# First expert group gathered alone and computed ahead of the other two, and the last gated tiles taken in halves

## The chip, the cores and the metric

The kernel runs on one core of a Trainium2 chip. The metric is device time in microseconds (us): the median of three runs of the kernel before is 731.2 us (730.85 to 732.66). Of one execution there is a profile; its own time was 730.38 us and its span, from the first to the last instruction, 728.4 us.

## The reference

One layer of a hybrid backbone for 384 tokens (128 context, 256 latent), width 1024. First a mixer (pooling and a bidirectional mLSTM), then a mixture of experts, which takes some 480 of the 730 us:

```python
s = sigmoid(h @ w_router)                      # 64 experts, group-limited top 6 per token
gu = einsum("td,edf->tef", h, w_expert_gu)     # (1024, 512) for each expert
act = silu(gu[..., :256]) * gu[..., 256:] * combine[..., None]
routed = einsum("tef,efd->td", act, w_expert_down)         # (256, 1024) for each expert
shared = (silu(gs[..., :256]) * gs[..., 256:]) @ w_shared_down    # gs = h @ w_shared_gu
x = x + gate_f * rmsnorm(routed + shared, g_post_ffn)
```

All is float32. Each expert has 2 MB of gate-and-up weights (`w_gu`) and 1 MB of down weights (`w_dn`); all 64 are read once.

## The kernel before

The code is written engine by engine (SP issues the large DMAs, ACT, DVE, POOL, PE), with semaphores between; the order on each engine is the order in which the code issues.

**Groups.** Only tokens that chose an expert are computed. The experts are ranked by their number of tokens; `plan()` packs two or three of them into a group of 128 slots (blocks of 32 slots, 1 to 3 blocks for an expert). There are 27 groups, and groups are gathered in batches: batch 0 holds groups 0, 1 and 2, each later batch four. Five slots in SBUF hold expert weights (`SLOTS`). The first five experts are fixed (0, 1, 2, 4, 3) and are loaded ahead; every later load waits until the group that used the slot has freed it: SP waits for `gu_used` (given at half and at the end of a group's gate-and-up products, `gate_up`, L2365) before it issues the next `w_gu` into the slot (L766, L772, L777), and for `dn_used` (end of the down products, L2373) before `w_dn` (L800, and L782 for slot 3, whose `w_dn` holds the shared expert's down weights until `sh_down(2)` is done).

**Gather.** `gather(b, c)` (L2258) makes chunk c (of 8) of the gathered and transposed tokens of batch b: six products, of three token tiles by two parts `h_hi`, `h_lo` (float32r), each with a 128x128 stationary tile and the one-hot matrix of the batch as moving operand, 384 columns for batch 0 and 512 for the others. Two PSUM banks alternate; ACT copies a finished chunk to `hgT` (`hgT_evac`, L1099).

**A group** on PE: the gate-and-up products of the group (32 or 64 instructions, which two or four at a time share the array; about 7 us), then outputs of the group before (`combine`, L2337), transposition of the activations (L2246, after ACT's `sil`, L1104, and DVE's `act`, L1748), pieces of the next batch's gather, the down products (L2373, 3.6 us), and at some groups the `slots` products (L2324), which find each slot's token and weight. DVE turns these into `idx` and `wsl` (`tokens_of`, L1670 and L1673).

**The start of the expert part**, in PE's order: the ranking of the experts, with `sh_down(0)` (down products of the shared expert, first token tile) between; `transposes(2, act_s)`, `sh_down(1)`; a wait for `oh_ready` (the one-hot matrices of groups 0, 1 and 2 from DVE, L1606); chunks 0 and 1 of the gather, `transposes(3, act_s)`, chunks 2 to 7; the slots products of batch 0; then group 0, in which `sh_down(2)` stands after the gate-and-up products. ACT and DVE follow the same order (`f_first(1)`, L1079, copies the result of `sh_down(1)`).

**The closing.** The total of each token tile i lies in PSUM in halves of 512 columns, n = 0 and 1, bank `TOTAL_BANK[2*i+n]`. After the last group's down products PE adds the last outputs, half 0 of the three tiles and then half 1 (L2488), and signals `total_done` for each tile with half 1. DVE multiplies a whole tile by its gate row (`gated`, L1852, 128x1024), ACT then takes the tile's squares (`squares`, L1161), and DVE `result` (L1860) makes x, which SP writes out.

Of the kernel before, what the change touches and what calls it, by code (L numbers as in the profile page):

```python
# [14 lines left out]
P = 128  # L15
D = 1024
NC = D // P
T_CTX, T_LAT = 128, 256
T = T_CTX + T_LAT
NT = T // P  # L20
# [197 lines left out]
def build_layer(nc, t_in, t_out):  # L218
    with ExitStack() as ctx:
# [247 lines left out]
        tw_ready, fhi_ready, flo_ready = sem("tw_ready"), sem("fhi_ready"), sem("flo_ready")  # L467
# [383 lines left out]
        def _(a):  # L851
# [231 lines left out]
            f_first(0)  # L1083
            actT_evac(2, actT_s)
            sh_silu(2)
            f_first(1)


            def hgT_evac(b, c):
# [24 lines left out]
                a.wait_ge(dn_used[s_last], loads + dn_base(s_last))  # L1114
                a.activation(y_hi[:, 512:1024], bank(source + 1), ACT.Copy).then_inc(yhi_ready, 1)

            for c in range(2):
                hgT_evac(0, c)
            actT_evac(3, actT_s)
            for c in range(2, NC):  # L1120
                hgT_evac(0, c)
            a.wait_ge(gate_out, 32)
            def group(k):

                s_last, loads = load_wait(USES[k][-1])
                chunks = chunks_of(k)
                gate(k, s_last, loads)
                actT_evac(k + (NT + 1), actT)
                for b, c in chunks:
                    hgT_evac(b, c)  # L1130
                if k < GROUPS - 1:
                    y_high(s_last, loads)
                else:
                    y_high_halves(s_last, loads)

            def group_closing(k):

# [30 lines left out]
            with a.If(n_pairs < 1):  # L1168
                a.wait_ge(f_added, FIRST_ADDED)
                for c in range(5):  # L1170
                    a.activation(f_hi[:, c, :], f_acc[:, c // 2, 512 * (c % 2):512 * (c % 2 + 1)], ACT.Copy)\
                        .then_inc(fhi_ready, 1)
                for k in range(LAST, GROUPS):
                    group_closing(k)
                own.link(a.activation(sum_sq2[:, 0:1], eps, ACT.Sqrt))
                for i in range(NT):
                    a.wait_ge(gated_ready, i + 1)
                    squares(i, bank(TOTAL_BANK[2 * i], 0, 1024))
            with a.Else():
                own.count = branch_count  # L1180
# [20 lines left out]
        def _(v):  # L1201
# [415 lines left out]

            owners = {}

            def first_onehot(j, columns, last=False):  # L1620

                for column in columns:
                    r, first, n = PLAN[j][column]
                    e = r if r < FIXED else v.value_load(table_r[0:1, r:r + 1], min_val=0, max_val=NE - 1)
                    owners[j, column] = e
                    ins = rows_of(e, onehot[0][:, :, P * j:P * j + P], BLOCK * first, BLOCK * n)
                    if last and column == columns[-1]:
                        ins.then_inc(oh_ready, 1)
                    else:
                        own.add(ins)  # L1630

            def first_weights():

                for (j, column), e in owners.items():
                    ins = weights_of(e, token_w[:, 0, j, :, :], column)
                    if (j, column) == (2, 2):
                        ins.then_inc(tw_ready, 1)
                    else:
                        own.add(ins)

# [46 lines left out]
            HALVES = [(0, CAP), (CAP, P)]  # L1687

            v.wait_ge(x_saved, 16)
            first_onehot(0, (0, 1))  # L1690
            v.wait_ge(rank_done, 1)
            ranks_of = bank(3, 4 * NE, 5 * NE)
            own.link(v.scalar_tensor_tensor(ranked[:, :], ranks_of[0:NE, :], const[0:NE, C_INDEX:C_INDEX + 1],
# [9 lines left out]
            first_onehot(2, (1, 2), last=True)  # L1703
            sh_a(2)
            own.wait()
            own.link(v.tensor_copy(comb2[:, :, :, 0], comb[:, :, :]))
# [7 lines left out]
            own.link(v.tensor_scalar(part[:, :], ranks_of, float(FIXED), -float(BLOCK), ALU.is_lt, ALU.mult))  # L1714
            own.link(v.scalar_tensor_tensor(alloc[:, :], alloc[:, :], float(CAP), part[:, :], ALU.add, ALU.add))
            own.link(v.tensor_tensor(part[:, :], counts, alloc[:, :], ALU.subtract))
            for g in range(3):
                tokens_of(3, g, g, parts_of(g))
            make_onehot(1, 0)
            v.wait_ge(gate_out, 32)  # L1720
            v.wait_ge(iota_ready, NT)

# [132 lines left out]
            def result(i):  # L1855
                v.wait_ge(fsq, i + 1)
                v.wait_ge(gated_ready, i + 1)
                own.link(v.reciprocal(rstd[:, i:i + 1], sum_sq[:, i:i + 1]))
                for cols in [slice(0, D)] if i < NT - 1 else [slice(0, 512), slice(512, D)]:
                    v.scalar_tensor_tensor(x[:, i, cols], last_t[i][:, cols], rstd[:, i:i + 1], x[:, i, cols],  # L1860
                                           ALU.mult, ALU.add).then_inc(y_out, 1)

            def closing(sources):
                v.wait_ge(gate_rows_in, 32)
                gated(0, sources[0])
                gated(1, sources[1])
                gated(2, sources[2])
                v.wait_ge(x_back, 16 * NT)
                result(0)
                result(1)  # L1870
                result(2)

            branch_count = own.count
            n_pairs = v.value_load(table_e[0:1, N_TAB:N_TAB + 1], min_val=0, max_val=OVER_PAIRS)
            with v.If(n_pairs < 1):
                own.link(v.tensor_copy(ident_f[:, :], ident))
                for c in range(5):
                    cols = slice(512 * (c % 2), 512 * (c % 2 + 1))
                    v.wait_ge(fhi_ready, c + 1)
                    v.tensor_tensor(f_lo[:, c // 2, cols], f_acc[:, c // 2, cols], f_hi[:, c, :].bitcast(F32), ALU.subtract)\  # L1880
                        .then_inc(flo_ready, 1)
                for k in range(LAST, GROUPS):
                    group_closing(k)
                low_y_halves(Y_CLOSING)
                closing(TOTAL_BANK[0::2])
            with v.Else():
                own.count = branch_count
                for k in range(LAST, GROUPS):
# [78 lines left out]
        def _(t):  # L1967
# [338 lines left out]
            t.wait_ge(order_item_ready, 1)  # L2306
            t.matmul(bank(3, 5 * NE, 6 * NE), ones[0:NE, :], diag_s[:, :], start=True, stop=True).then_inc(order_done, 1)
            transposes(2, act_s)
            sh_down(1)
            t.wait_ge(hi_ready, NT)  # L2310
            t.wait_ge(lo_ready, NT)
            t.wait_ge(oh_ready, 1)
            t.wait_ge(a_ready, 2)
            gather(0, 0)
            gather(0, 1)
            transposes(3, act_s)
            for c in range(2, NC):
                gather(0, c)

            def slots(rows, weights, j, owners):  # L2320

# [75 lines left out]
                down_part(0, 1, tiles, False, target).then_inc(first_half_done, 1)  # L2397
                down_part(1, 1, tiles, True, target)

            t.wait_ge(tw_ready, 1)  # L2400
            t.wait_ge(ident_ready, NT)
            batch_slots(0)

            def combines(k):

                for c in range(6 if k else 0):
# [12 lines left out]
            def group_gate_up(k, cs=range(NC), target=GATE):  # L2419

                b, j = BATCH_OF[k]
                uses, tiles = weights_of(k)
                if 0 in cs:
                    t.wait_ge(hgT_ready, NC * (b + 1))
                full = 3 * NC // 4 if k == GROUPS - 1 else NC // 2
                if k == GROUPS - 1 and NC // 2 in cs:
                    t.wait_ge(gu_third, 16 * len(uses))
                gate_up(tiles, lambda c: hgT[:, unit[b][c, j], :], uses,
                        [full if halved(n) else 0 for n in USES[k]], cs, target)

            def group(k):

                uses, tiles = weights_of(k)
                b, j = BATCH_OF[k]
                group_gate_up(k)
# [12 lines left out]

                def piece(n):
                    if n < len(pieces):  # L2450
                        gather(*pieces[n])

                some_outputs(2)
                piece(0)
                if k == 0:
                    sh_down(2)
                transposes(k + (NT + 1), act)
                piece(1)
                some_outputs(2)
                piece(2)  # L2460
                some_outputs(1)
                piece(3)
                some_outputs(1)
                if k < GROUPS - 1:
                    down(k, tiles, uses)
                else:
                    down_last(k, tiles, uses, Y, lambda: None)
                if k == OVER_STEP + 1:
# [40 lines left out]
            def closing_groups():  # L2509
# [38 lines left out]
                for n in range(2):  # L2548
# [3 lines left out]
                    t.wait_ge(y_ready, GROUPS + n)  # L2552
                    for i in range(NT):
                        ins = total_part(2 * i + n, k % 2, y_lo, True)
                        if n:
                            ins.then_inc(total_done, 1)

            assert len(BATCHES[NB - 1]) == BATCH
            for k in range(LAST):
# [102 lines left out]
```

## Time and profile before

| | |
|---|---|
| median of 3 runs | 731.2 us |
| profiled execution | 730.38 us, span 728.4 us |
| PE, DVE, ACT, POOL busy | 683.9, 388.8, 193.3, 85.3 us |
| granted TensorE clock, mean | 0.989 |
| DMA | 259.14 MB, 356 GB/s over the span |
| DMA in the expert part | 423 GB/s from 375 to 710 us |

The expert part runs from about 242 us to 712 us, the closing from there to the end. A row of the timeline gives start and duration of an instruction, or of several of one kind merged (xcount). Matmuls overlap, so the step from one start to the next, not the duration, is what one costs in a stream; a duration of PE contains some 0.17 us of latency.

### The profile page before, as it was taken

What the parts mean: (1) busy time and instruction counts of PE and PEld (TensorE: products, weight loads), DVE (VectorE), ACT (ScalarE), POOL (GpSimd) and SP (SyncE); (2) the same over time, 40 slices, a digit from 0 to 9 for tenths busy, and PEclk for the clock granted to TensorE, in tenths of its full rate; (3) what the DMA queues carried; (4) which work ended last, traced back from release to release, by engine and by line L of the source; (5) the groups of instructions that cost most, each with busy time, mean ns of one, the idle gap of its engine ahead of it and who ended that gap; (6) DMA issues with size and microseconds to landing.
All of it is one profiled execution on the core that took longest, in us unless ns stands there. A gap on an engine that the chain in (4) does not pass through costs nothing.

```text
span 728.4 us, 11392 instructions
## 1 busy us (share of the span) xinstructions
PE 683.9 (94%) x4209; PEld 399.2 (55%) x4209; DVE 388.8 (53%) x1000; ACT 193.3 (27%) x327; POOL 85.3 (12%) x52
## 2 busy tenths in 40 slices
PE   1799999989999999999999999999999999998993
PEld 1689888768856645544444544454445445444431
DVE  3388999695295544454444434454445436442114
ACT  3244334473373311211111111111111121130113
POOL 2445553513201000000000000000000000000000
PEclk9899999999999999999999999999999999999997
DMA  9999866815489469999999999999999999999994
GB/s 323 373 348 331 263 232 232 287 61 173 146 327 422 204 238 420 423 426 422 404 384 425 425 422 424 422 425 424 425 425 425 428 421 427 422 426 423 420 408 176
DMA packets 51012, 259.14 MB, mean 356 GB/s; under 512 B 6704, under 2 KB 9312, under 8 KB 32904
## 3 DMA queue, kind: packets, MB, share of 16 engines
q1 hardware_dynamic: 46816, 252.50, 86.1%
q0 software_dynamic: 1584, 4.90, 2.0%
q10 hardware_dynamic: 2552, 0.98, 0.5%
q8 instruction: 35, 0.57, 0.3%
q14 instruction: 25, 0.20, 0.1%
HBM read 254.64 MB, written 3.71 MB: 355 GB/s over the span
## 4 chain that ended last, share of the span: by engine, by line
PE 71%; DMA 12%; DVE 9%; SPq 4%; issue 2%; ACT 1%; POOL 0%; DVEq 0%; ACTq 0%
PE psum L2365 22%; PE psum L2373 10%; PE psum L2258 9%; PE psum L2337 8%; DMA w_gu<-in_w_expert_gu 7%; PE psum L598 4%; DVE psum L1303 4%; PE psum L600 4%; PE psum L599 4%; PE psum L2239 3%; DMA w_gu<-in_w_ada 3%; DMA w_dn<-in_w_expert_down 2%; SPq L794 1%; PE psum L1980 1%; PE psum L2324 1%
## 5 line engine op out<-in xcount | busy, mean ns | idle before, releaser
L2365 PE MATMUL psum<-w_gu,hgT 128*32 128x512 f32 (+1 forms) x1280 | 191.4, 594 | 2.6 <-DMA w_gu<-in_w_expert_gu 2.6
L2365 PEld LDWEIGHTS psum<-w_gu,hgT 128*32 128x32 f32 (+1 forms) x1280 | 57.7, 119 | 128.0 <-issue 127.9
L1770 DVE TENSOR_TENSOR f_acc<-f_acc,psum 128x512 f32<-128x512 f32 x132 | 86.6, 684 | 43.4 <-PE psum L2337 43.4
L2373 PE MATMUL psum<-w_dn,actT 128*32 128x512 f32 (+1 forms) x640 | 98.7, 596 | 1.4 <-DMA w_dn<-in_w_expert_down 0.9
L1748 DVE SCALAR_TENSOR_TENSOR act<-sil,wsl,psum 128x256 f32<-128x256 f32 x27 | 18.4, 681 | 127.9 <-ACT sil L1104 118.7
L583 POOL TENSOR_TENSOR w_lo<-w_gu,w_hi 128x2048 fp32r<-128x2048 f32 x13 | 59.8, 4600 | 73.8 <-ACT w_hi L874 73.8
L2258 PE MATMUL psum<-onehot,h_lo 128*128 128x512 f32 (+1 forms) x168 | 66.6, 396 | 0.0
L2258 PE MATMUL psum<-onehot,h_hi 128*128 128x512 f32 (+1 forms) x168 | 65.0, 387 | 0.6 <-DVE onehot L1606 0.6
L1754 DVE TENSOR_TENSOR y_lo<-psum,y_hi 128x1024 fp32r<-128x1024 f32 x26 | 31.8, 1223 | 51.2 <-ACT y_hi L1108 51.2
L2373 PEld LDWEIGHTS psum<-w_dn,actT 128*32 128x32 f32 (+1 forms) x640 | 27.0, 119 | 58.5 <-issue 57.7
L1104 ACT ACTIVATE sil<-psum 128x256 f32<-128x256 f32 x27 | 10.4, 384 | 173.8 <-PE psum L2365 173.8
L2337 PE MATMUL psum<-y_hi,onehotT 128*128 128x512 f32 x132 | 54.4, 412 | 0.0
L2337 PE MATMUL psum<-y_lo,onehotT 128*128 128x512 f32 x132 | 51.7, 392 | 0.0
L1108 ACT ACTIVATE y_hi<-psum 128x1024 fp32r<-128x1024 f32 x26 | 26.6, 1024 | 94.5 <-PE psum L2373 94.5
L1099 ACT ACTIVATE hgT<-psum 128x512 f32<-128x512 f32 (+1 forms) x56 | 32.6, 582 | 61.9 <-PE psum L2258 61.9
L1303 DVE SCALAR_TENSOR_TENSOR psum<-w_gu,scT,psum 128x512 f32<-128x512 f32 x72 | 48.1, 749 | 0.0
L598 PE MATMUL psum<-w_hi,tT_hi 128*128 128x512 f32 x120 | 47.4, 395 | 0.1
L600 PE MATMUL psum<-w_hi,tT_lo 128*128 128x512 f32 x120 | 46.8, 390 | 0.0
L599 PE MATMUL psum<-w_lo,tT_hi 128*128 128x512 f32 x120 | 46.7, 389 | 0.0
L874 ACT ACTIVATE w_hi<-w_gu 128x2048 fp32r<-128x2048 f32 x14 | 26.8, 1914 | 57.9 <-DMA w_gu<-in_w_in 25.4
L1606 DVE TENSOR_SCALAR onehot<-const,posm 128x64 fp32r<-128x64 f32 (+2 forms) x192 | 36.0, 245 | 3.6 <-issue 3.4
L2337 PEld LDWEIGHTS psum<-y_hi,onehotT 128*128 128x128 f32 x132 | 24.7, 187 | 23.2 <-issue 18.1
(317 smaller groups left out, 859.5 us busy)
## 6 DMA issues: line engine op xcount, KB each, us to landing
w_gu<-in_w_expert_gu SPq DMA_DIRECT2D x49, 2048.0 KB, 17.7
w_dn<-in_w_expert_down SPq DMA_DIRECT2D x61, 1024.0 KB, 15.5
w_gu<-in_w_expert_gu SPq DMA_DIRECT2D x27, 1024.0 KB, 15.4
w_gu<-in_w_ada SPq DMA_DIRECT2D x12, 2048.0 KB, 13.5
w_gu<-in_w_in SPq DMA_DIRECT2D x4, 2048.0 KB, 12.8
w_gu<-in_w_out SPq DMA_DIRECT2D x2, 2048.0 KB, 10.1
bc<-mod_rows POOLq DMA_DIRECT2D x6, 512.0 KB, 7.5
w_gu<-in_w_expert_gu SPq DMA_DIRECT2D x6, 512.0 KB, 20.4
```

The lines of the kernel that those rows point to most:

```text
L583: engine.tensor_tensor(w_lo[s][:, cs, :], w_gu[s][:, cs, :], w_hi[half][:, :, :].bitcast(F32), ALU.subtract)\
L598: t.matmul(out, lhs[0], rhs[0], start=start, stop=False)
L599: t.matmul(out, lhs[0], rhs[1], start=False, stop=False)
L600: return t.matmul(out, lhs[1], rhs[0], start=False, stop=stop)
L1099: a.activation(dst, src, ACT.Copy).then_inc(hgT_ready, 1)
L1303: ins = v.scalar_tensor_tensor(out, w, k, part, ALU.mult, ALU.add)
L1606: ins = v.tensor_scalar(dst, iota[:, 0:width], posm[:, i, bass.ds(e, 1)], None, ALU.is_equal)
L1770: v.tensor_tensor(dst, dst, bank(5 + n), ALU.add).then_inc(f_added, 1)
L2258: ins = t.matmul(bank(c % 2, 0, width), part[:, i, c, :], onehot[b % 2][:, i, 0:width], start=(n == 0), stop=(n == 2 * NT - 1))
L2337: ins = t.matmul(bank(5 + n), onehotT[par][:, i, :], part[:, 512 * n:512 * (n + 1)], start=(part is y_hi), stop=(part is y_lo))
L2365: ins = t.matmul(bank(target)[rows, :], column(c)[:, rows], w_gu[s][:, c, :], start=(c == 0), stop=(c == NC - 1), tile_position=(0, rows.s ...
L2373: ins = t.matmul(bank(target + n)[rows, :], actT[:, j, rows], w_dn[s][:, j, 512 * n:512 * (n + 1)], start=(j == 0), stop=(j == 1), tile_po ...
```

## The change

At the start of the expert part PE no longer gathers three groups at once. `sh_down(1)`, `transposes(3)` and the slots products are moved behind the first group's gate-and-up products; group 0 is gathered alone (`first_gather`, 128 moving columns), and groups 1 and 2 later (`next_gather`, 256 moving columns): chunks 0 and 1 before `sh_down(2)`, chunks 2 to 7 behind the down products of group 0. ACT's copies are split in the same manner, with `f_first(1)`, `actT_evac(3)` moved into group 0. The one wait for `oh_ready` before the gather becomes one for the one-hot matrix of group 0 alone (`first_ready` 1); `oh_ready` and the token weights (`first_ready` 2, before `tw_ready`) are waited for after the gate-and-up products. On DVE `make_onehot(1, 0)` moves ahead of the `tokens_of` of batch 0. In the closing `total_done` is given for each half of each tile, DVE gates six halves in the order in which PE completes them, and ACT's squares of tile i wait for the fourth, fifth and sixth of them. (The other branch, with overflow rows, keeps whole tiles; it doesn't run with these inputs.)

```diff
 # ACT
-            f_first(1)                      # behind sh_silu(2)
-            for c in range(2):
-                hgT_evac(0, c)
-            actT_evac(3, actT_s)
-            for c in range(2, NC):
-                hgT_evac(0, c)
+            def first_evac(c):
+                a.wait_ge(g0_done, c + 1)
+                a.activation(hgT[:, c, :], bank(c % 2, 0, P), ACT.Copy).then_inc(g0_ready, 1)
+            def next_evac(c):
+                a.wait_ge(hgT_done, c + 1)
+                a.activation(hgT[:, :, :].rearrange("p (g c) q -> p c g q", c=NC)[:, c, 1:3, :],
+                             bank(c % 2, 0, 2 * P).rearrange("p (g q) -> p g q", q=P), ACT.Copy).then_inc(hgT_ready, 1)
+            for c in range(NC):
+                first_evac(c)
             a.wait_ge(gate_out, 32)
             def group(k):
                 gate(k, s_last, loads)
+                if k == 0:
+                    f_first(1)
+                    actT_evac(3, actT_s)
+                    for c in range(2):
+                        next_evac(c)
                 actT_evac(k + (NT + 1), actT)
...
                 y_high(s_last, loads)
+                if k == 0:
+                    for c in range(2, NC):
+                        next_evac(c)
...
                 for i in range(NT):
-                    a.wait_ge(gated_ready, i + 1)
+                    a.wait_ge(gated_ready, NT + i + 1)
                     squares(i, bank(TOTAL_BANK[2 * i], 0, 1024))
 # DVE
-            first_onehot(0, (0, 1))
+            first_onehot(0, (0, 1), last=first_ready)
...
+            make_onehot(1, 0)
             for g in range(3):
                 tokens_of(3, g, g, parts_of(g))
-            make_onehot(1, 0)
...
+            def gated_half(i, n):
+                v.wait_ge(total_done, NT * n + i + 1)
+                cols = slice(512 * n, 512 * (n + 1))
+                v.tensor_tensor(last_t[i][:, cols], bank(TOTAL_BANK[2 * i + n]), gate_rows[min(i, 1)][:, cols], ALU.mult)\
+                    .then_inc(gated_ready, 1)
+            def closing_by_halves():
+                v.wait_ge(gate_rows_in, 32)
+                for n in range(2):
+                    for i in range(NT):
+                        gated_half(i, n)
+                v.wait_ge(x_back, 16 * NT)
+                for i in range(NT):
+                    result(i, NT + i + 1)
 # PE
             transposes(2, act_s)
-            sh_down(1)
+            def first_gather(c):
+                if c >= 2:
+                    t.wait_ge(g0_ready, c - 1)
+                for n, (i, part) in enumerate(EVERY):
+                    ins = t.matmul(bank(c % 2, 0, P), part[:, i, c, :], onehot[0][:, i, 0:P],
+                                   start=(n == 0), stop=(n == 2 * NT - 1))
+                ins.then_inc(g0_done, 1)
+            # next_gather(c): the same with hgT_ready, bank(c % 2, 0, 2 * P), onehot[0][:, i, P:3 * P], hgT_done
             t.wait_ge(hi_ready, NT)
             t.wait_ge(lo_ready, NT)
-            t.wait_ge(oh_ready, 1)
+            t.wait_ge(first_ready, 1)
             t.wait_ge(a_ready, 2)
-            gather(0, 0)
-            gather(0, 1)
-            transposes(3, act_s)
-            for c in range(2, NC):
-                gather(0, c)
+            for c in range(NC):
+                first_gather(c)
-            t.wait_ge(tw_ready, 1)
-            t.wait_ge(ident_ready, NT)
-            batch_slots(0)
...
             def group(k):               # group_gate_up(0) waits for g0_ready, NC
                 group_gate_up(k)
...
+                if k == 0:
+                    t.wait_ge(oh_ready, 1)
+                    t.wait_ge(first_ready, 2)
+                    t.wait_ge(ident_ready, NT)
+                    t.wait_ge(actT_ready, 2)
+                    batch_slots(0)
+                    sh_down(1)
+                    t.wait_ge(wsl_ready, 3)
+                    transposes(3, act_s)
+                    for c in range(2):
+                        next_gather(c)
+                    sh_down(2)
                 some_outputs(2)
                 piece(0)
-                if k == 0:
-                    sh_down(2)
                 transposes(k + (NT + 1), act)
...
                     down(k, tiles, uses)
+                if k == 0:
+                    for c in range(2, NC):
+                        next_gather(c)
...
                         ins = total_part(2 * i + n, k % 2, y_lo, True)
-                        if n:
-                            ins.then_inc(total_done, 1)
+                        ins.then_inc(total_done, 1)
```

## Rows read from the trace of the kernel before

**Rows 1.** Stretches: length, busy by engine, clock, DMA share and GB/s (last).
```profile
245.00:262.50 17.50, 16.88 (x88) 11.95 (x88) 7.08 (x45) 5.40 (x11) 0.00 (x0) 1.00 0.06 18
262.50:352.50 90.00, 89.53 (x504) 43.33 (x502) 44.17 (x151) 15.91 (x27) 0.00 (x0) 1.00 1.01 420
352.50:357.50 5.00, 5.00 (x25) 3.25 (x22) 2.13 (x4) 1.36 (x3) 0.00 (x0) 1.00 0.95 341
...
375.00:710.00 335.00, 332.23 (x1991) 155.24 (x1993) 145.12 (x371) 58.13 (x98) 0.00 (x0) 1.00 1.01 423
```
**Rows 2.** Waits of PE from 560 us on: total, times, longest.
```profile
PE psum L2365 <- DMA w_gu<-in_w_expert_gu: 2.6, 3, 2.1
PE psum L2373 <- DMA w_dn<-in_w_expert_down: 0.9, 1, 0.9
```
**Rows 3.** Issues of weight loads on SP: start, issue time, count.
```profile
261.15 4.26 SPq L777 DMA_DIRECT2D w_gu<-in_w_expert_gu  x4
268.06 0.34 SPq L782 DMA_DIRECT2D w_dn<-in_w_expert_down  x1
272.53 1.50 SPq L800 DMA_DIRECT2D w_dn<-in_w_expert_down  x2
276.34 4.56 SPq L777 DMA_DIRECT2D w_gu<-in_w_expert_gu  x6
...
354.11 0.86 SPq L772 DMA_DIRECT2D w_gu<-in_w_expert_gu  x2
```
**Rows 4.** PE's timeline around group 0, gather rows between left out.
```profile
242.45 0.44 PE L2246 MATMUL psum<-const,act_s 128*128 128x128 f32 x2
243.36 3.70 PE L2270 MATMUL psum<-w_dn,actT_s 128*128 128x512 f32 x8 [0.47 <-ACT actT_s L1072]
247.68 0.42 PE L2258 MATMUL psum<-onehot,h_hi 128*128 128x384 f32 x1 [0.62 <-DVE onehot L1606]
...
256.31 1.06 PE L2324 MATMUL psum<-token_w,onehot 128*128 128x6 f32 x9
257.31 7.09 PE L2365 MATMUL psum<-w_gu,hgT 128*64 128x512 f32 x32
264.32 3.70 PE L2270 MATMUL psum<-w_dn,actT_s 128*128 128x512 f32 x8
267.86 0.38 PE L2246 MATMUL psum<-const,act 128*128 128x128 f32 x2
268.72 3.65 PE L2373 MATMUL psum<-w_dn,actT 128*64 128x512 f32 x16 [0.47 <-ACT actT L1072]
272.30 7.07 PE L2365 MATMUL psum<-w_gu,hgT 128*32 128x512 f32 x64
```
**Rows 5.** Gather of batch 1, 512 columns: two successive products.
```profile
281.03 0.39 PE L2258 MATMUL psum<-onehot,h_lo 128*128 128x512 f32 x1
281.26 0.40 PE L2258 MATMUL psum<-onehot,h_hi 128*128 128x512 f32 x1
```
**Rows 6.** Closing, in time: PE, DVE, ACT.
```profile
714.65 0.86 PE L2488 MATMUL psum<-y_lo,onehotT 128*128 128x512 f32 x3
714.65 0.69 DVE L1761 TENSOR_TENSOR y_lo<-psum,y_hi 128x512 fp32r<-128x512 f32 x1 [0.22 <-ACT y_hi L1115]
716.05 0.86 PE L2488 MATMUL psum<-y_lo,onehotT 128*128 128x512 f32 x3
716.55 1.23 DVE L1852 TENSOR_TENSOR last_t<-psum,gate_ctx 128x1024 f32<-128x1024 f32 x1 [1.21 <-PE psum L2488]
717.69 2.34 DVE L1852 TENSOR_TENSOR last_t<-psum,gate_lat 128x1024 f32<-128x1024 f32 x2
717.87 1.02 ACT L1161 ACTIVATE last_sq<-psum 128x1024 f32<-128x1024 f32 x1 [1.73 <-DVE last_t L1852]
719.02 0.30 ACT L1162 ACTIVATE small<-small 128x1 f32<-128x1 f32 x1
719.96 0.15 DVE L1858 RECIPROCAL small<-small 128x1 f32<-128x1 f32 x1
```

More of the change, by code:

```diff
@@ L466, in build_layer @@
         f_done, f_added = sem("f_done"), sem("f_added")
-        tw_ready, fhi_ready, flo_ready = sem("tw_ready"), sem("fhi_ready"), sem("flo_ready")
+        g0_done, g0_ready = sem("g0_done"), sem("g0_ready")
+        first_ready, fhi_ready, flo_ready = sem("first_ready"), sem("fhi_ready"), sem("flo_ready")
         oh_ready, slots_done, wsl_ready = sem("oh_ready"), sem("slots_done"), sem("wsl_ready")
@@ L1618, in _, with first_onehot @@
             owners = {}
-            def first_onehot(j, columns, last=False):
+            def first_onehot(j, columns, last=None):
                 for column in columns:
@@ L1626, in first_onehot @@
                     ins = rows_of(e, onehot[0][:, :, P * j:P * j + P], BLOCK * first, BLOCK * n)
-                    if last and column == columns[-1]:
-                        ins.then_inc(oh_ready, 1)
+                    if last is not None and column == columns[-1]:
+                        ins.then_inc(last, 1)
                     else:
@@ L1636, in first_weights @@
                     if (j, column) == (2, 2):
-                        ins.then_inc(tw_ready, 1)
+                        ins.then_inc(first_ready, 1)
                     else:
@@ L1702, in _ @@
             first_onehot(1, (1, 2))
-            first_onehot(2, (1, 2), last=True)
+            first_onehot(2, (1, 2), last=oh_ready)
             sh_a(2)
@@ L1853, in gated, with result @@
                                 gate_rows[min(i, 1)][:, :], ALU.mult).then_inc(gated_ready, 1)
-            def result(i):
+            def gated_half(i, n):
[3 more added lines that the diff above has]
+                    .then_inc(gated_ready, 1)
+            def result(i, made):
                 v.wait_ge(fsq, i + 1)
-                v.wait_ge(gated_ready, i + 1)
+                v.wait_ge(gated_ready, made)
                 own.link(v.reciprocal(rstd[:, i:i + 1], sum_sq[:, i:i + 1]))
@@ L1864, in closing @@
                 v.wait_ge(gate_rows_in, 32)
-                gated(0, sources[0])
-                gated(1, sources[1])
-                gated(2, sources[2])
+                for i in range(NT):
+                    gated(i, sources[i])
                 v.wait_ge(x_back, 16 * NT)
-                result(0)
-                result(1)
-                result(2)
+                for i in range(NT):
+                    result(i, i + 1)
+            def closing_by_halves():
+                v.wait_ge(gate_rows_in, 32)
+                for n in range(2):
+                    for i in range(NT):
+                        gated_half(i, n)
+                v.wait_ge(x_back, 16 * NT)
+                for i in range(NT):
+                    result(i, NT + i + 1)
             branch_count = own.count
@@ L1884, in _ @@
                 low_y_halves(Y_CLOSING)
-                closing(TOTAL_BANK[0::2])
+                closing_by_halves()
             with v.Else():
@@ L2308, in _, with next_gather @@
             transposes(2, act_s)
-            sh_down(1)
+            def first_gather(c):
[5 more added lines that the diff above has]
+                ins.then_inc(g0_done, 1)
+            def next_gather(c):
+                if c >= 2:
+                    t.wait_ge(hgT_ready, c - 1)
+                for n, (i, part) in enumerate(EVERY):
+                    ins = t.matmul(bank(c % 2, 0, 2 * P), part[:, i, c, :], onehot[0][:, i, P:3 * P],
+                                   start=(n == 0), stop=(n == 2 * NT - 1))
+                ins.then_inc(hgT_done, 1)
             t.wait_ge(hi_ready, NT)
             t.wait_ge(lo_ready, NT)
-            t.wait_ge(oh_ready, 1)
+            t.wait_ge(first_ready, 1)
             t.wait_ge(a_ready, 2)
-            gather(0, 0)
-            gather(0, 1)
-            transposes(3, act_s)
-            for c in range(2, NC):
-                gather(0, c)
+            for c in range(NC):
+                first_gather(c)
             def slots(rows, weights, j, owners):
@@ L2422, in group_gate_up @@
                 uses, tiles = weights_of(k)
-                if 0 in cs:
+                if k == 0:
+                    t.wait_ge(g0_ready, NC)
+                elif 0 in cs:
                     t.wait_ge(hgT_ready, NC * (b + 1))
@@ L2467, in group @@
                     down_last(k, tiles, uses, Y, lambda: None)
+                if k == 0:
+                    for c in range(2, NC):
+                        next_gather(c)
                 if k == OVER_STEP + 1:
```

## Prediction

> **What bounds the kernel now.** I read the 40 slices of the page first, then the busy time by stretches, then PE's waits, then the SP queue's issues against PE's timeline, and last the closing. The stretches [rows 1] show two resources that are both full in the expert part: PE is busy 89.53 of 90 us and 332.23 of 335, and the DMA engines carry 420 to 423 GB/s with a busy share of 1.01. Only two stretches of DMA stand out. From 245.0 to 262.5 it carries 18 GB/s: the five preloaded slots are full, and nothing may be loaded until group 0's products free one. From 352.5 to 357.5 it carries 341 GB/s. Which of the two sets the time? Up to 560 us PE waits for no expert weights at all; after that it waits 2.6 us in three places for gate-and-up weights and 0.9 us once for down weights, all late [rows 2]. So in the first half PE sets the pace. The last group's down products, at about 712 us, wait for the last load, so the end is set by the load stream. That stream has run without a hole since the one at 355 us, and it restarted there with an issue at 354.11 us [rows 3], which waited for a slot that PE freed. The time is therefore: the moment at which PE frees slots up to 354 us and a little beyond, then a fixed volume at 423 GB/s, then the closing.
>
> **The first group alone.** I take the stretch from 242.45 us (`transposes(2)`) to 272.30 us (group 1's gate-and-up products), 29.85 us, and set it up anew from the rows [rows 4]. In a stream, the step between starts is the cost. Before: `sh_down` costs 3.54 us (264.32 to 267.86), group 0's gate-and-up 7.01, its down products 3.58, nine slots products 1.00 (0.111 us each), two transpositions 0.14, the 48 gather products of 384 columns (256.31 - 247.68 - 0.14) / 48 = 0.177 us each. A hand-over PE to ACT and back (transposition, ACT's copy of 256 columns, next product) takes 0.86 to 0.91 us from start to start, so 0.72 to 0.77 of waiting.
>
> The gather is now 48 products of 128 columns and 48 of 256, in place of 48 of 384. No row shows either width in float32r. From below: 512 columns step by 0.23 us (281.03 to 281.26) [rows 5] and 384 by 0.177, so 0.055 for each 128 columns; this line gives 0.12 for 256 and 0.066 for 128. From above: the 128 columns can't be dearer than at the float32 rate, where 8 instructions (4 products) of 512 columns take 3.54 us, so 0.22 us for 128 columns; the 256 columns not dearer than 384 are, 0.177. The nearest row for the narrow one is the slots product: it too has a new 128x128 float32r stationary tile for each product, streams only 6 columns, and steps by 0.111 us. So a new stationary tile costs 0.11 us, whatever streams behind it. I take 0.11 for 128 columns and 0.12 for 256: 5.3 + 5.76 = 11.1 us, against 8.5 before.
>
> The Trainium skill has a rule that speaks against this split: TensorE: Matmul & The Clock Gate, section "LDWEIGHTS (loading the stationary operand)", gives a weight load the time of its columns at 1.2 GHz, whatever is multiplied. By its figure 128 columns are an estimated 107 ns, and the trace's 0.111 agrees. By that rule alone the two gathers would be 96 x 0.107 = 10.3 us, and the sum below 0.8 us less.
>
> The new stretch: transpositions 0.14; first gather 5.3; wait for ACT's last copy 0.7; gate-and-up 7.01; slots 1.0; `sh_down(1)` 3.54; `transposes(3)` 0.14; two chunks 1.44; `sh_down(2)` 3.54; transposition of group 0 and its hand-over 0.86; down 3.58; six chunks 4.32, with 0.1 at chunk 4, which waits for a copy that ACT makes only after `y_hi`; wait for the last copy 0.7. Sum 32.4 us, which is **2.5 us more** than before. The edits that cost nothing have cover: `sh_down(1)` keeps its 3.54 us but loses its hand-over (0.77) and the 0.62 for `onehot` in front of the gather [rows 4], and the two new waits on a last copy (0.7 each) replace these. The wait for `wsl_ready` before `transposes(3)` lies behind `sh_down(1)`: DVE needs 1.7 us for the tokens and has 3.5; without that cover it would cost 1.8. `f_first(1)` and the copy for `sh_down(2)` finish on ACT while the two chunks run; queued behind them are the copies of these chunks, which nobody needs before chunk 4. `make_onehot(1, 0)` (1.2 us of DVE) moves into time in which DVE sits idle for the slots. ACT's and DVE's waits for `gate_out` come earlier in their order, but those writes were issued near 225 us. Bounds of the stretch: with 0.066 for 128 columns 0.4 us more than before, with hand-overs of 0.9 and 0.177 for the 256 columns 5.6 more, with 0.22 for 128 columns 7.8 more.
>
> **What the loads make of it.** The gate-and-up products of group 0 start at 242.45 + 6.1 = 248.6, which is 8.7 us earlier, and free the first half slots at about 252.4 (before: issue at 261.15 [rows 3], 3.84 after their start). Those four loads (4 MB at 423 GB/s, 10 us) are done 9 us earlier. But the next releases are tied to later PE work: slot 3's down weights behind `sh_down(2)` (265.4, before 268.06), group 0's down weights at 269.9 (before 272.53), and group 1's six half loads at 276.34 + 2.5 = 278.8. Between them the queue runs dry again and again: 4 MB end at 264, 1 MB runs 267 to 270, 2 MB 272 to 277, and the next begin near 281. Before, the same 13 MB ran without a hole from 263 to 295; now they end at 281 + 14.8 = 296. The head start of 9 us is gone within group 1. From there on PE, which never waits in this stretch, is 2.5 us late with every release, also with the one at 354.11, where the queue was already empty. The last load lands 2.5 us later, at 714.4, and PE's 3.5 us of waits stay, since both streams move alike.
>
> **The closing by halves** [rows 6]. DVE can start half 0 of tile 0 when its own `y_lo` ends at 715.3 and PE's first half-0 product, started at 714.65, is done. A 512-column operation from PSUM takes 0.69 (the `y_lo` row) and steps by some 0.6, half of the 1.15 of a whole tile (716.55 to 717.69 is 1.14). Six halves: 715.3 to 719.0, against 720.03 before. ACT's first squares wait for the fourth half, done near 717.8; they started at 717.87 before, so they don't move. `fsq` comes at 719.02 + 0.30 = 719.32. The first reciprocal stood at 719.96 because DVE was gating until then; it now stands at 719.35. The three results follow in a row on DVE, so the end moves by **-0.6 us** (bounds: 0, if ACT's chain is slower than this, to -1.1, if it were not there).
>
> **Sum.** +2.5 - 0.6 = +1.9 us. For the profiled execution 730.38 gives 732.3; the median of the runs, 0.8 above that execution, 731.2 gives **733.1 us**, that is 0.26% slower. A measurement of this kernel can tell about 0.3% (2.2 us) from no change, so this counts just as within it.
>
> **Rivals.**
> A. *Narrow products at the float32 rate.* If a float32r product of 128 columns costs 0.22 us, the first gather is 10.6 us, 5.3 more: 738.4 us. It decides from 0.117 us per product on, where the total passes +2.2. Against it: the slots products with 6 columns show no slow rate; for it: 6 columns would hide such a rate under the 0.11, and the kernel nowhere else streams fewer than 256 float32r columns at length.
> B. *The head start carries.* If the load stream kept some of its 8.7 us, the end would be PE's: 2.5 later, less the 3.5 us of waits [rows 2], less 0.6: 729.6 us. For it: the hole from 245 to 262.5 is the only large one. Against it: 341 GB/s at 355 us says that the stream is emptied by PE's releases, which then erase any lead.
> C. *Narrow products cost their columns.* At 0.066 us the stretch is 0.4 us longer and the total is 731.0. The same page of the Trainium skill, section "Back-to-back issue gap", gives a sustained 81 ns for 128 columns; by that figure, an estimate, the first gather is 3.9 us and the total 731.7. Against it stands the 0.111 of the slots row.
> D. *Another cover fails*, such as ACT's queue holding back `sh_down(2)`: up to 1 us, 734.
>
> **Chances.** Forecast 0.65 (the sum is good to about 0.8 us: 0.42 of it below the bound of 2.2 us, 0.23 above), A 0.13 (slower), B 0.09 (0.05 within, 0.04 faster), C 0.07 (0.06 within, 0.01 faster), D 0.06 (0.04 slower, 0.02 within). Within 0.3%: 0.42 + 0.05 + 0.06 + 0.02 = 0.55. Slower: 0.23 + 0.13 + 0.04 = 0.40. Faster: 0.05. The range reaches A's price above and B's below: 729.8 to 738.4; the forecast's own is 732.3 to 734.2.
>
> **What would show it.** Gate-and-up of group 0 starting at 248.6 and of group 1 at 274.8; a step of 0.11 us for the 128-column products and 0.12 for the 256-column ones; DMA holes before 281 us and again near 357; the last down weights at 714.4; the first reciprocal right behind the first `fsq`, no longer 0.65 us later. If group 1 starts at 274.8 and yet the last load lands before 712.5, the argument on the load stream is wrong; if the 128-column products step by 0.2, A is right; if group 1 starts before 273, the stretch was mis-summed.

## The result, and the profile after

The changed kernel takes 732.34 us (median of 13 runs) against 731.2 us before: ratio 1.0027, 95% interval 1.0015 to 1.0039. The ratio says 0.27% slower, the two medians alone 0.16%; both lie inside the 0.3% within which the prediction did not tell a change from none. The forecast was 733.1 us, 0.26%. The profiled execution took 732.18 us, its span is 730.2 us.

PE's timeline of the changed kernel around group 0; the products of the two gathers are left out but for the first ones of each:

```profile
242.96 0.44 PE L2273 MATMUL psum<-const,act_s 128*128 128x128 f32 x2
243.15 0.30 PE L2342 MATMUL psum<-onehot,h_hi 128*128 128x128 f32 x1
...
244.07 0.27 PE L2342 MATMUL psum<-onehot,h_hi 128*128 128x128 f32 x1
244.18 0.28 PE L2342 MATMUL psum<-onehot,h_lo 128*128 128x128 f32 x1
...
249.07 7.09 PE L2407 MATMUL psum<-w_gu,hgT 128*64 128x512 f32 x32 [0.37 <-ACT hgT L1119]
256.08 1.17 PE L2366 MATMUL psum<-token_w,onehot 128*128 128x6 f32 x9
257.11 3.68 PE L2297 MATMUL psum<-w_dn,actT_s 128*128 128x512 f32 x8
...
261.32 0.28 PE L2351 MATMUL psum<-onehot,h_hi 128*128 128x256 f32 x1
261.44 0.28 PE L2351 MATMUL psum<-onehot,h_lo 128*128 128x256 f32 x1
...
262.25 3.60 PE L2297 MATMUL psum<-w_dn,actT_s 128*128 128x512 f32 x8
...
266.54 3.65 PE L2415 MATMUL psum<-w_dn,actT 128*64 128x512 f32 x16 [0.47 <-ACT actT L1073]
...
275.23 3.21 PE L2407 MATMUL psum<-w_gu,hgT 128*32 128x512 f32 x28 [0.47 <-ACT hgT L1123]
```

To be seen: the 128-column products step by 0.11 us and the 256-column ones by 0.12, and the stretch from the transposition to group 1 is 32.27 us where it was 29.85 [rows 4]. Group 0 starts 8.2 us earlier, group 1 2.9 us later; 0.5 of that the profiled execution brought with it from the stage before.

The stretches of the changed kernel (the last two columns are DMA share and GB/s), which answer to [rows 1]:

```profile
245.00:262.50 17.50, 17.13 (x98) 10.17 (x97) 8.55 (x50) 3.95 (x12) 0.00 (x0) 1.00 0.61 241
262.50:352.50 90.00, 89.05 (x516) 46.07 (x516) 43.13 (x147) 18.06 (x33) 0.00 (x0) 1.00 0.92 374
375.00:710.00 335.00, 332.88 (x1992) 156.09 (x1990) 147.11 (x374) 58.73 (x99) 0.00 (x0) 1.00 1.01 423
...
264.00:281.00 17.00, 16.05 (x115) 8.14 (x117) 6.03 (x23) 3.60 (x8) 0.00 (x0) 1.00 0.60 209
281.00:295.00 14.00, 14.00 (x89) 8.35 (x78) 6.76 (x20) 3.29 (x7) 0.00 (x0) 1.00 1.00 418
```

The load engines start earlier (241 instead of 18 GB/s up to 262.5 us) and are then fed at half rate up to 281 us, as the forecast said: the bytes that had come early are missing later. The SP issues say when (they answer to [rows 3]):

```profile
252.91 4.26 SPq L778 DMA_DIRECT2D w_gu<-in_w_expert_gu  x4
265.88 0.34 SPq L783 DMA_DIRECT2D w_dn<-in_w_expert_down  x1
270.36 1.41 SPq L801 DMA_DIRECT2D w_dn<-in_w_expert_down  x2
279.05 4.79 SPq L778 DMA_DIRECT2D w_gu<-in_w_expert_gu  x6
...
357.03 0.86 SPq L773 DMA_DIRECT2D w_gu<-in_w_expert_gu  x2
```

PE's waits for weights (to compare with [rows 2]) are 2.0 and 0.9 us:

```profile
PE psum L2407 <- DMA w_gu<-in_w_expert_gu: 2.0, 2, 1.6
PE psum L2415 <- DMA w_dn<-in_w_expert_down: 0.9, 1, 0.9
```

and the closing, which answers to [rows 6], runs from the start of the last pass of the last group's down products (714.38; before 711.99) to the end in 15.8 us instead of 16.4:

```profile
714.38 1.92 PE L2415 MATMUL psum<-w_dn,actT 128*32 128x512 f32 x16 [0.86 <-DMA w_dn<-in_w_expert_down]
717.04 0.85 PE L2541 MATMUL psum<-y_lo,onehotT 128*128 128x512 f32 x3
717.65 0.68 DVE L1872 TENSOR_TENSOR last_t<-psum,gate_ctx 128x512 f32<-128x512 f32 x1
720.04 1.27 DVE L1872 TENSOR_TENSOR last_t<-psum,gate_lat 128x512 f32<-128x512 f32 x2
721.37 0.29 ACT L1176 ACTIVATE small<-small 128x1 f32<-128x1 f32 x1
721.75 0.16 DVE L1878 RECIPROCAL small<-small 128x1 f32<-128x1 f32 x1 [0.43 <-issue]
```

The last tile's gating now ends at 721.31, near the first root (721.66), and the reciprocal follows it at 721.75; before, the reciprocal stood 0.64 us behind its root.

### The profile page after: what moved, and what is told of

It reads as the page before. It is cut to its first block, busy times and chain, and to the rows that moved or that the text cites. A ratio compares the mean times of both kernels' runs of the same rounds, so it can differ in the third digit from the quotient of the medians.

```text
span 730.2 us, 11500 instructions
## 1 busy us (share of the span) xinstructions
PE 689.2 (94%) x4257; PEld 403.9 (55%) x4257; DVE 388.7 (53%) x1003; ACT 194.6 (27%) x335; POOL 85.3 (12%) x52
## 4 chain that ended last, share of the span: by engine, by line
PE 81%; DMA 8%; SPq 4%; DVE 4%; issue 1%; ACT 1%; POOL 0%; DVEq 0%; ACTq 0%
PE psum L2407 23%; PE psum L2415 11%; PE psum L2285 9%; PE psum L2379 9%; PE psum L599 5%; PE psum L601 5%; PE psum L600 5%; DMA w_gu<-in_w_expert_gu 4%; PE psum L2266 3%; DMA w_gu<-in_w_ada 2%; DMA w_dn<-in_w_expert_down 2%; SPq L795 1%; PE psum L2366 1%; PE psum L2007 1%; PE psum L2297 1%
## 5 line engine op out<-in xcount | busy, mean ns | idle before, releaser
L2285 PE MATMUL psum<-onehot,h_lo 128*128 128x512 f32 x144 | 58.6, 407 | 0.0
L2285 PE MATMUL psum<-onehot,h_hi 128*128 128x512 f32 x144 | 56.8, 395 | 0.0
L1099 ACT ACTIVATE hgT<-psum 128x512 f32<-128x512 f32 x48 | 28.7, 597 | 56.8 <-PE psum L2285 56.8
```

Source lines behind the costliest of these rows:

```text
L2285: ins = t.matmul(bank(c % 2, 0, width), part[:, i, c, :], onehot[b % 2][:, i, 0:width], start=(n == 0), stop=(n == 2 * NT - 1))
```

## Experiments

Two measures are used. The ratio is of device times against the kernel before on the same chip. L is read from each profile: the time from `transposes(2)` (242.45 us in the profile before) to the start of the last pass of the last group's down products (711.99), which leaves out the first 240 us, where profiled executions differ by up to 3.5 us. Before, L is 469.54 us; after, 471.42. Two kernels that are alike up to that point for all that matters (e1 and e6) have 469.10 and 469.28, so L is good to some 0.4 us.

The traces also keep, for each load, the times at which its sixteen parts completed. There are as many DMA engines, and each part is taken here as the share of one engine; no row names the engine. Where a part is spoken of below, its time is from there.

**e1, the closing alone, on the kernel before.**
```diff
-                closing(TOTAL_BANK[0::2])
+                closing_by_halves()         # and total_done, squares as in the change
```


> The kernel before with nothing but the closing by halves. Theory P (the prediction's): DVE gates earlier, the first reciprocal follows the first fsq at once instead of 0.65 us later: span 0.6 us shorter from the last down product on, total -0.6 us (730.6 where before is 731.2), too small for the timing, to be read from the trace: last down product to end 15.8 us instead of 16.4. Rival: ACT's squares now wait longer and set the end: 0 or more.

729.94 us, ratio 0.9988 (0.9977 to 0.9999). From the last down products to the end it is 15.75 us. Confirmed by the tail of the profile; the interval of the ratio lies below 1 and includes the 0.6 us forecast. Of the versions that load and compute everything it is the only one with its interval below 1.

**e2, the first group alone, without the closing.**
```diff
-                closing_by_halves()
+                closing(TOTAL_BANK[0::2])   # total_done and squares as before too
```


> The changed kernel with the closing as before, so only the first group alone. Theory P: +2.5 us (0.34%), the difference between group 1's start in the two traces, carried to the end. Rival B (the earlier loads pay back some of it): less than +1.5.

Ratio 1.0030 (1.0016 to 1.0044), L 471.53, which is 2.0 us above the kernel before and 2.4 above e1. P's 2.5 us (0.34%) are within the interval, and B's 1.5 (0.21%) too. L speaks for P when e1 is the reference; against the kernel before alone it lies halfway between the two, so this run does not decide by itself.

**e3, loads 10 to 21 in halves, on the kernel before.**
```diff
 def halved(n):
-    return n < HALVED_FIRST or n >= HALVED_LAST
+    return n < 22 or n >= HALVED_LAST
```


> The kernel before, with one constant changed: the gate-and-up loads number 10 to 21 are issued in two halves, each when its half slot is free (before, only 5 to 9 and the last ones were). Theory P: the load stream restarted at 354 and 371 us with a PE release; now half of the data is let go 3.5 us earlier, the holes (341 GB/s in 352.5 to 357.5, 351 GB/s in 365 to 375: 1.0 + 1.7 us) go, the stream ends 2.7 us earlier, PE's 3.5 us of waits shrink by as much: -2.5 us (-0.35%). Rival: the holes have no weight, PE's own work sets the end: 0. Rival: loads of 1 MB are slower than those of 2 MB: above 0.

Ratio 1.0002 (0.9990 to 1.0013), L 469.64. The holes do go, yet nothing is gained. Stretches of e3, then the same at the end:

```profile
352.50:357.50 5.00, 5.00 (x25) 3.25 (x22) 2.12 (x4) 1.37 (x3) 0.00 (x0) 1.00 1.01 421
365.00:375.00 10.00, 10.00 (x73) 5.14 (x66) 3.90 (x6) 1.36 (x3) 0.00 (x0) 1.00 0.98 405
...
711.00:712.00 1.00, 0.17 (x8) 0.06 (x5) 0.00 (x0) 0.00 (x0) 0.00 (x0) 1.00 0.66 266
```

and of the kernel before:

```profile
711.00:712.00 1.00, 0.12 (x6) 0.04 (x3) 0.00 (x0) 0.00 (x0) 0.00 (x0) 1.00 0.93 373
```

In e3 the mean share falls to 0.66 already between 711 and 712 us, but PE's wait for the last load ends at 711.97, as before. The completions of the parts show why a hole in the mean need not be one in the stream. In the kernel before, the first part of the 2 MB load issued at 354.11 completed 6.52 us after the first part of the load ahead of it (354.53 to 361.05); its last part completed 4.89 us after the last part ahead of it (357.97 to 362.86). Such a load takes 4.89 us in the steady stream (344.69 to 349.58). So the fastest part stood still for 1.6 us there, and the slowest not at all. This is theory R: the slowest engines still had a queue when the mean showed a hole. In its strict form (no pause since the first refill at 261 us) it doesn't hold: at the next 2 MB load, issued at 370.69, the last part took 6.03 us (373.91 to 379.94).

The completions of the last load of down weights, in us from `transposes(2)`:

| | before | e1 | e6 | e3 | e8 | e12 | changed | e11 |
|---|---|---|---|---|---|---|---|---|
| mean of the sixteen parts | 465.68 | 465.81 | 465.79 | 464.63 | 464.46 | 465.44 | 467.77 | 466.78 |
| last part | 469.41 | 468.96 | 469.14 | 469.50 | 467.52 | 469.46 | 471.29 | 469.80 |

In e3 the mean part is 1.1 us ahead, the last part not. The last rival of the expectation (loads of 1 MB are slower) holds in part: one takes 2.48 to 2.49 us, so two take 4.97 where one of 2 MB takes 4.89, by estimate 1.0 us for the twelve loads. Even so the last part was 1.6 us ahead near 395 us. It lost this by 446 us, in two steps of 1.0 us (395.39 to 401.26, where 4.89 is the steady step) and 0.9 us (440.56 to 443.98, steady 2.49). What delayed single parts there is not shown.

**e4, closing, halves, and a covered hand-over together.**
```diff
-                if k == 0:
-                    sh_down(2)
+                if k == 0:
+                    sh_down(2, (0,))
                 transposes(k + (NT + 1), act)
+                if k == 0:
+                    sh_down(2, (1,))
```


> The kernel before with the closing by halves, the halved loads 10 to 21, and in group 0 sh_down(2) cut in two around the transposition, so that ACT's copy of actT is covered (0.7 us less on PE before group 1). Theory P: -0.6 for the closing, -2.5 for the loads, and for the 0.7 us of PE between 0 (if the load stream then sets the whole end) and -0.7: -3.1 to -3.8 us, 727.7 where before is 731.2. Rival (PE's work alone sets the end): -1.3.

Ratio 0.9996 (0.9986 to 1.0005), L 469.18. A miss: in the profile only the closing's 0.7 us reaches the end (15.72 us of tail); L is within its scatter of the kernel before. The split does bring group 1 forward (14.45 us after group 0, before 14.99), and the last load lands no earlier.

**e5, 1.86 us more PE work in groups 1 and 2.**
```diff
             def gather(b, c, products=range(2 * NT)):
+                if b == 1 and products[0] == 0:      # e6: b == NB - 1
+                    t.matmul(...the first product once more..., start=True, stop=True)
```


> The kernel before with one gather product more (512 columns, 0.232 us) in each of the 8 chunks of batch 1, in groups 1 and 2: PE has 1.86 us more to do there, near 280 to 310 us. Theory P (prediction: PE's releases in this part decide when the load stream restarts at 354 us): +1.9 us (0.25%). Theory R (formed on the run with the halved loads: the last load's landing is set by the slowest of the DMA engines, which since its start at 261 us has never stood still, so that it has some slack to the releases): less than +1.9, by that slack.

Ratio 1.0023 (1.0013 to 1.0033), L 471.07, 1.5 us above the kernel before and 1.9 above the mean of e1 and e6: the slack is 0.4 us at most.

**e6, the same work in the last batch.**

> The same 1.86 us of additional gather products, but in the chunks of the last batch, in four groups between 570 and 645 us. P and R alike: the loads lie 20 us and more in the queue there, a release 1.9 us later costs nothing, and PE's waits (0.3 us at 599, 2.05 at 669) shrink by as much: 0, at most +0.2 us. Rival (PE's own work sets the end everywhere): +1.9.

Ratio 1.0004 (0.9989 to 1.0019), L 469.28; PE's wait for gate-and-up weights falls from 2.6 to 0.3 us. As expected: late PE work is paid from the waits.

**e7, one late load cut** (w_dn number 40, so one expert computes with mostly old weights; so it is in e8 and e12).
```diff
+                    if n == 40:                      # e8, e12: n == 11
+                        sp.dma_start(w_dn[s][:, 0:1, 0:256], ...).then_inc(dn_in[s], 16)
+                        continue
```


> The kernel before, with one load of down weights (number 40, near 500 us) cut from 1 MB to 128 KB; the expert is then computed with mostly stale down weights. 0.92 MB less at 425 GB/s are 2.16 us. P and R alike: the last load lands 2.1 us earlier, which PE's 3.5 us of waits can give: -2.1 us (-0.28%). Rival (PE sets the end): 0.

Ratio 0.9962 (0.9949 to 0.9976), L 467.54: -2.0 us. The load stream sets the end.

**e8, one early load cut, with the halves of e3.**

> The kernel with the halved loads 10 to 21, and the load of down weights number 11 (near 313 us) cut from 1 MB to 128 KB (stale down weights for that expert). Theory R: the stream has no hole behind 263 us, so a cut near 313 us counts in full: -2.1 us (-0.28%) against the kernel before. Theory P: the stream is held by PE's releases near 354 us, bytes taken away ahead of that count nothing: 0.

Ratio 0.9978 (0.9963 to 0.9993), L 467.66: -1.9 us. R's number, not P's. In the table at e3 it is the last part that moved by this much; the mean part moved by 1.2.

**e12, the same early cut without the halves.**

> The kernel before, loads not halved, with the load of down weights number 11 (near 313 us) cut from 1 MB to 128 KB (stale down weights for that expert), to see how far the slowest engine's queue is from running dry at PE's releases near 354 us. If it is far from it: -2.1 us, as with the halved loads. If it is on the verge (as the run with more PE work, +1.7 of 1.86, and the one with 0.7 us less PE work before group 1, which gained nothing, together say): between 0 and -0.4 us.

Ratio 1.0006 (0.9992 to 1.0019): nothing gained. L can't be read here. After PE's wait at 670 us the granted clock of this profile was 0.50 for some 3 us, the products behind it lasted 8.77 us instead of 7.08 (the rows of e12 and of the kernel before), and from there on PE was behind the loads and didn't wait for the last one:

```profile
670.20 8.77 PE L2369 MATMUL psum<-w_gu,hgT 128*32 128x512 f32 x64 [2.06 <-DMA w_gu<-in_w_expert_gu]
...
669.35 7.08 PE L2365 MATMUL psum<-w_gu,hgT 128*32 128x512 f32 x64 [2.05 <-DMA w_gu<-in_w_expert_gu]
```

The completions tell it without PE: the last part of the last load is at 469.46, before 469.41. They also show where the gain went. Ahead of the hole the last part is 2.4 us earlier than before (110.67 against 113.07 from `transposes(2)`, two loads ahead of the one issued there). At the load issued at 354.84 it takes 6.91 us (356.32 to 363.23) where it took 4.89: now the slowest part stands still too, 2.0 us. With e8 this shows that both conditions hold at once. With whole loads, the bytes taken away are lost in a larger hole at PE's release near 354 us; with halved loads the weights are let go earlier, and they count in full.

**e9, the head start taken away** (changed kernel).
```diff
+                if k == 0:
+                    sp.wait_ge(hgT_done, 2)
```


> The changed kernel, with SP held before its first refills until PE has done the second chunk of the gather of groups 1 and 2 (262.3 us instead of 252.9), so that the head start of the loads is gone, and with it nothing else. Theory P and its amended form R (the holes behind 264 us use the head start up): the 4 MB then end at 274 and the six loads of group 1 still start at about 281: the same as the changed kernel, +1.8 us against before, at most 0.4 more. Rival B (the early loads pay something back): clearly more, up to +5.

Ratio 1.0032 (1.0017 to 1.0047), L 471.66, 0.2 us above the changed kernel. Loads that start 9 us earlier are worth 0.2 us, less than L can tell.

**e10, first gather with the `h_hi` parts alone** (changed kernel).
```diff
-                for n, (i, part) in enumerate(EVERY):
+                for i in range(NT):                  # h_hi only, 3 products instead of 6
```


> The changed kernel, with the first gather made of the h_hi parts alone (24 products of 128 columns fewer; group 0's tokens lose their low parts). All theories in which the narrow products are what the change costs: 24 x 0.111 = 2.7 us less on PE before group 0 and group 1, so that group 1 starts 0.2 us earlier than in the kernel before; the end gives back 1.8 to 2.4 of it: between -0.6 and 0 us against before. Rival (the cost is in the waits and the order, not in the products): +1.8.

Ratio 1.0042 (1.0027 to 1.0057): a plain miss, slower than with twice the products. PE's timeline and three windows of one microsecond (the granted clock is third from the end):

```profile
243.12 0.86 PE L2342 MATMUL psum<-onehot,h_hi 128*128 128x128 f32 x6
244.28 3.21 PE L2342 MATMUL psum<-onehot,h_hi 128*128 128x128 f32 x18 [0.30 <-ACT hgT L1119]
247.86 9.70 PE L2407 MATMUL psum<-w_gu,hgT 128*64 128x512 f32 x32 [0.37 <-ACT hgT L1119]
```

```profile
246.00:247.00 1.00, 0.96 (x6) 0.88 (x6) 0.53 (x3) 0.46 (x3) 0.00 (x0) 0.67 0.87 360
252.00:253.00 1.00, 1.00 (x4) 0.24 (x2) 0.54 (x3) 0.00 (x0) 0.00 (x0) 0.50 0.00 0
253.00:254.00 1.00, 1.00 (x8) 0.39 (x6) 0.00 (x0) 0.00 (x0) 0.00 (x0) 0.92 0.00 0
```

With three products to a chunk PE has to wait for ACT's copies (it is busy 4.23 of the 4.9 us), and from about 246.3 to 253 us the granted clock is 0.50 (the 1.2 GHz level): the gate-and-up products take 9.63 us instead of 7.01, and group 1 starts 33.69 us after the transposition instead of 32.27. The mean clock of the whole execution was 0.982 to 0.985 in ten of the eleven runs of e10 (0.986 to 0.991 in those of the changed kernel), and the one run with 0.987 was the fastest, 731.08 us; so most runs of e10 seem to have such a fall, not the profiled one alone. That the pauses cause it is likely, but not shown. So this run does not price the products. The price of the products rests on the steps in the timeline of the changed kernel.

**e11, the changed kernel with the halves of e3.**

> The changed kernel with the loads 10 to 21 in halves. Theory R: in the changed kernel the load stream is held by PE's releases (holes at 281, 295 to 310, 355 to 380); with the halves the later holes go and the stream runs from 281 on. 13 MB are then in 1.0 us later than before: last landing +1.0, closing -0.6: +0.4 us against before, 1.4 less than the changed kernel. Rival (as the halves brought nothing to the kernel before, they bring nothing here): +1.8.

Ratio 0.9999 (0.9985 to 1.0013), L 469.94: 1.5 us less than the changed kernel (1.4 expected). The same edit that brought nothing to the kernel before brings this here, because here PE's releases hold the stream: at its hole near 357 us the changed kernel's last part takes 5.54 us (359.22 to 364.76) where the steady step is 4.89, and at the last load mean and last part both come 2 us later than before (table at e3). DMA of the changed kernel in 295 to 310 and 355 to 360 us:

```profile
295.00:310.00 15.00, 15.00 (x105) 8.64 (x105) 6.50 (x23) 3.05 (x6) 0.00 (x0) 1.00 0.98 371
355.00:360.00 5.00, 5.00 (x25) 3.06 (x22) 1.80 (x3) 1.14 (x3) 0.00 (x0) 1.00 0.80 295
```

and of e11:

```profile
295.00:310.00 15.00, 15.00 (x102) 8.64 (x94) 6.03 (x20) 2.50 (x6) 0.00 (x0) 1.00 1.00 415
355.00:360.00 5.00, 5.00 (x23) 3.85 (x22) 3.08 (x5) 1.37 (x3) 0.00 (x0) 1.00 1.01 419
```

## Why the prediction was right, and where not

**The stretch on PE.** Forecast 32.4 us, +2.5; measured 32.27, +2.4. The two terms that no row showed came out at the value taken from the nearest row: 0.111 us for a 128-column product (as the slots products), 0.117 for a 256-column one. Rival A (0.22) and rival C (0.066) fall with this. Rival D falls too: no wait in this stretch is longer than 0.47 us. The rule of the Trainium skill that the prediction weighed, of the weight load that takes its columns' time at 1.2 GHz (TensorE: Matmul & The Clock Gate, "LDWEIGHTS (loading the stationary operand)"), holds here: 0.111 us per product while its figure for 128 columns is 0.107; the 256-column ones, 0.117, lie a little above it. The sustained 81 ns for 128 columns of the same page's "Back-to-back issue gap" was not reached by these float32r products.

**The head start.** Forecast: gone within group 1. The stream runs at 209 GB/s from 264 to 281 us, and e9 takes the head start away at a price of 0.2 us. Rival B falls.

**From group 1 to the last load.** Forecast: the 2.5 us arrive whole at the last landing. L moved by 1.9 us against the kernel before and by 2.3 against e1; of the parts of the last load the mean one moved by 2.1 and the last one by 1.9. So the size was right within what L can tell. The forecast that PE's 3.5 us of waits stay was 0.6 us off (2.9), which is as much as L falls short of 2.5; e1, with 2.7 us of waits, shows that this much is scatter.

The reason was only half of it. The prediction said that the stream has no hole after the one at 355 us, that the queue is empty there and restarts with PE's release. The kernel before has a second hole from 365 to 375 us (351 GB/s), and at 354 only the faster parts of the loads stood still (1.6 us), the slowest didn't. e3 (holes gone, nothing gained) and e8 (bytes away ahead of 354 us, 1.9 us gained once the halves are there) show that the slowest part sets the end. e4 (group 1 earlier, nothing gained) fits this. e5 (1.5 to 1.9 of 1.86 us lost) and e12 (nothing gained by the same cut with whole loads, the slowest part now standing still for 2.0 us) say that PE's releases come as late as that stream allows, within 0.4 us.

The kernel before stands on this edge: work taken off one side alone gains nothing, work added on PE's side before 354 us is paid almost in full. The change lies on PE's side of it, so the number came out; to this extent it was luck. A change that had made this stretch of PE shorter would have been forecast wrongly by the same reasoning, as e3 and e4 were, by 2.5 us and more. That a part is one engine's share is taken, and what delays single parts stays open. The Trainium skill says, in a remark on one measured case, that a bulk load runs at the pace of its slowest engine (DMA: Bandwidth & Descriptors, "iDMA fabric — 4 AXI ports for 8 engines, asymmetric across TPBs"); the completions of the parts agree: in the kernel before the last load's mean part is in 3.7 us ahead of its last one, and PE waits for the last.

**The closing.** -0.6 forecast, 15.8 against 16.4 us in both pairs (after and before, e1 and e2). Right, with the chain as described: DVE's gating ends before the first root, and ACT's first squares start as far behind the last down products as before (5.84 and 5.88 us).

**Sum.** Forecast +1.9 us. Measured: +2.0 by the ratio (0.27% of 731, interval 1.1 to 2.9), +1.1 by the medians, and by the two profiled executions +1.3 (L +1.9, tail -0.6; their times differ by 1.8, of which 0.5 arose before this part). The forecast is right within this spread, and closer than it can be checked.

## What to carry to other kernels

Cutting a gather into narrower pieces costs a new stationary tile per piece; below some width the price no longer falls with the columns (here 0.177 us for 384, 0.117 for 256, 0.111 for 128 and for 6). Starting loads earlier helps only if the slots after them come free earlier too: ask for each load of the next 20 us which release it waits for. And a hole in the mean DMA rate is no proof that the stream is idle: compare the steps of the first and the last parts of the loads, or take bytes away ahead of it and behind it, before spending work on closing it.

## What was not expected of the hardware

The granted clock fell to 0.50 for some 7 us in e10, during a run of 24 narrow products in 4.4 us with pauses at the copies, and made products that take 7.01 us at full clock 9.63 long; in the changed kernel, with 48 such products in 5.5 us and no pauses between, it stayed at 1.00. A pause alone doesn't decide it: in e12 the clock fell to 0.50 after PE's wait of 2.06 us at 670 us, and in the kernel before it stayed at 1.00 after a wait of 2.05 us at the same place. And a hole of 2.7 us in the mean DMA rate (341 and 351 GB/s against 425) could be closed without any gain at the last landing.
